# A hybrid attention and RWKV-7 layer on one core: A products on four tiles, the decay's banks ahead of a split, and two constants written on the chip

## The chip, the cores and the metric

The kernel runs on one core of a Trainium2 chip. A core has TensorE (PE in the profile; its weight loads are PEld), VectorE (DVE), ScalarE (ACT), GpSimd (POOL) and SyncE (SP), which here only issues transfers. Each engine runs its own queue in order, and semaphores tie the queues together. The metric is the device time of one execution in microseconds; lower is better. The kernel before took 186.41 us, the median of three runs (186.04 to 188.05).

## The reference

One layer over 256 tokens of width 1024. After an RMS norm, one projection of 1024 to 4224 columns feeds two groups of eight heads of 64 channels. The attention group (q, k, v and a gate) is causal softmax attention with rotary q and k; with 256 tokens its one block holds the whole sequence. The RWKV-7 group has r, k, v, a gate, and two ranks of 64 that give the decay and the learning rate a. Each token mixes with the one before (the shift), and a matrix state runs along the sequence:

```
w_log = -softplus(-(decay_bias + tanh(w_down) @ decay_up)) - 0.5
decay = exp(-exp(w_log));  a = sigmoid(iclr_bias + a_down @ iclr_up)
kk    = k * k_k, normalised per head;  k = k * (1 + (a - 1) * k_a)
sa    = state . (-kk_t)
state = state * decay_t + sa * (kk_t * a_t) + v_t * k_t
y_t   = state . r_t
```

Then a norm per head, a bonus sum(r * k * r_k) * v, both gates, one output projection to 1024 columns, the residual and a last RMS norm. Everything is float32.

## The kernel before

**Projections.** The weights come in 41 pieces of 128 x 2 x 512 (wd with the two ranks, then k, r, v, ga, aq, ak, av, gb with four pieces each, wo with eight). Each piece is split into a high and a low part: SyncE loads it into one of four raw buffers (`load`, L448), ScalarE writes the high part (`split_hi`, L562), GpSimd, or VectorE for a few pieces, subtracts to get the low part (`split_lo`, L530 and L765). TensorE multiplies three times: high by high, high by low, low by high (L1166 to L1168, and L1259, L1260 for k's first pieces). A raw buffer is loaded again when its low part is done.

**Order.** One table, `ORDER` (L77), lists jobs. Every engine walks it and does its own part of each job; an entry `("on", "dve", ...)` is only for the engines that it names. At `("w", b, q)` TensorE does piece q of block b, ScalarE splits the piece four further on, GpSimd subtracts that one, SyncE loads the one four further on. A job that waits holds up what stands behind it in the same queue. Banks of PSUM are handed out in the table's order: projections take banks 0 to 3, all else 4 to 7.

**The recurrence in chunks.** 256 tokens are four chunks of 64; with four pairs of heads that makes 16 units (pair, chunk), the two heads of a pair in partitions 0 to 63 and 64 to 127. `upw` and `upa` project the two ranks up; ScalarE takes tanh of the decay's banks (L633) and turns upa's banks into a and its gain (L639, L644). `decay`: VectorE adds 1 (L869) and takes the running sum inside each chunk by a scan whose factor is a mask with a zero at each chunk's start (L871); ScalarE takes its two exponentials (L650, L651). `gains`, `sq` and `bk1` scale k by them. `kn` and `nT` bring the norms of kk, with tokens on partitions, into `nrm` and `d_neg`.

**A and its inverse.** `A` (L1346) is, for each unit and head, the 64 x 64 product of kr and bk: 32 products. Chunks 0 and 1 go to one bank and chunks 2 and 3 to the next; head par of a pair uses rows 64 par of the array and writes partitions 64 par. VectorE multiplies each bank by `d_neg` into `a_neg` (the tile kk, L970). I + A has to be inverted: SyncE writes `a_neg` to `a_scratch` in memory (`a_out`, L479) and reads the 16 x 16 diagonal blocks back, one per partition (`gather`, L485); ScalarE copies them to PSUM (`neg`, L666), and VectorE inverts them by rows (L833, L836) from unit blocks that it first copies from the constants (L829). `t_out` and `scatter` bring the inverses back into the tiles t_inv and u_inv, and Y1, T1, U1, Y2, U2 double the blocks to 32 and 64, each in two halves of eight units. Then, chunk by chunk, `R` forms the right side (L926 scales it by -1 over the norm), `SA` solves it with u_inv, `St` makes the next state and `Yc` the output.

**What VectorE does in order around the inverse**: `take v` (the shift of v, L793) after the first four rows of the inverse, then the other rows, then the sums of v (L1056, L1062) and `rks` (rk_hl, L951), which the bonus matmuls of TensorE (L1335) wait for. In ScalarE's queue the split of ga's last piece stands ahead of `take v` (pad_a, L626). In SyncE's queue `a_out` stands behind the load of ga's second piece, and the load of ga's last piece behind the gathers.

**Constants.** `const` is one array with 128 rows: the identity is loaded first, all other columns in a second transfer (L472) behind k's last piece. GpSimd starts with memsets of small tiles and then, for k's first two pieces, casts the high part itself (L535).

Of the kernel before, what the change touches and what calls it, by code (L numbers as in the profile page):

```python
# [41 lines left out]
for _name, _n in (("ident", P), ("gram_mask", P), ("head_ind", 32),  # L42
                  ("row_mask", 1), ("lo_rows", 1), ("scan", 2 * SEQ), ("causal", 3 * P), ("cos", TT * HEAD),
                  ("sin", TT * HEAD), ("block_eye", BASE * BASE)):
    CONST[_name] = (_at, _at + _n)
    _at += _n
# [3 lines left out]
for _name, _n in (("mu_r", PAIRS), ("mu_k", PAIRS), ("mu_v", PAIRS), ("mu_w", 1), ("decay_bias", PAIRS),  # L50
# [29 lines left out]
    ("w", "k", 0), ("upw", 0), ("upw", 1), ("upa", 0), ("upa", 1), ("on", "dve", "lo", 4),  # L80
# [90 lines left out]
def hybrid_layer(nc, x, w_blocks, up, const, param, spread, final_gain, a_scratch, t_scratch, out):  # L171
# [6 lines left out]
    with ctx:  # L178
# [50 lines left out]
        head_rk = sb("head_rk", [P, PAIRS, 32])  # L229
        rk_hl = sb("rk_hl", [P, SEQ], f32r)  # L230
# [79 lines left out]
        zeroed = sem("zeroed")  # L310
        drv_done = sem("drv_done")
# [122 lines left out]

        def filled16(bank):
            return bank[:, 0:8 * BASE].rearrange("p (u c) -> p u c", c=BASE)
# [80 lines left out]
        def _(pool):  # L517
# [8 lines left out]
            nc.gpsimd.memset(sav[0:C, :, :, :], 0.0).then_inc(zeroed, 1)  # L526
            def split_lo(n):
# [225 lines left out]
        def _(dve):  # L753
# [70 lines left out]
            def invert(first, last):  # L824
# [3 lines left out]
                if first == 1:  # L828
                    V.tensor_copy(blk[:, 1, :], cn("block_eye")).then_inc(inv_step, 1)  # L829
                    full_bank(dve, ("neg",))  # L830
# [10 lines left out]
            def dve_part(item):  # L841
# [22 lines left out]
                elif kind == "decay":  # L864

                    for j in range(2):
# [4 lines left out]
                        V.tensor_tensor_scan(c, cn("scan"), t, 0.0, ALU.mult, ALU.add).then_inc(cs_done, 1)  # L871
# [39 lines left out]
                elif kind == "nT":  # L911

                    bank = full_bank(dve, item)
                    for cc in range(2):
                        for par in range(2):
                            src = bank[64 * cc:64 * cc + 64, 0:TT * P].rearrange("p (t a s) -> p t a s", a=PAIRS, s=32)
                            dst = nrm[64 * par:64 * par + 64, :].rearrange("p (t b a) -> p t b a", t=TT, b=2)
# [4 lines left out]
                elif kind == "R":  # L922
                    c = a[0]
                    bank = full_bank(dve, item)
                    d = d_neg[:, c * PAIRS:(c + 1) * PAIRS].unsqueeze(2).to_broadcast([P, PAIRS, C])
# [57 lines left out]
                elif kind == "S":  # L983

                    taken(dve, "ak", TT - 1)
                    for h in (2 * a[0], 2 * a[0] + 1):
# [3 lines left out]
                        for t in range(TT):  # L990
                            lo, hi = (0, P) if t == 0 else (P, 3 * P)
                            ins = V.tensor_tensor_reduce(out=pr[:, h % 2, lo:hi], in0=bank[:, lo:hi], in1=cn("causal")[:, lo:hi],
# [165 lines left out]
        def _(pe):  # L1158
# [179 lines left out]
            def a_matrix(half):  # L1338
                bank = free_bank(pe, ("A", half))
                pe.wait_ge(kr_done, 2)  # L1340
                pe.wait_ge(bk_done, 2)
                for n in range(8):
                    c, p = 2 * half + n // PAIRS, n % PAIRS
                    u = p * CHUNKS + c
                    for par in range(2):
                        ins = mm(bank[rows(par), n * C:(n + 1) * C], kr[rows(par), u, 0, :], bk[rows(par), u, 0, :],  # L1346
                                 start=True, stop=True)
                fill(ins, ("A", half))
# [339 lines left out]
```

## Time and profile before

| what | value |
|---|---|
| median of the runs | 186.41 us (186.04 to 188.05) |
| the profiled execution's own time | 185.7 us |
| its span | 183.6 us |
| granted TensorE clock, mean | 0.996 |
| TensorE busy | 173.6 us (95%) |
| TensorE weight loads busy | 151.0 us (82%) |
| VectorE busy | 119.8 us (65%) |
| ScalarE busy | 94.0 us (51%) |
| GpSimd busy | 88.0 us (48%) |
| share of the chain that ended last: TensorE, VectorE, DMA, ScalarE | 61%, 10%, 9%, 7% |

The span is the time between the first and the last record of the profiled execution; the rest of its own time lies around it. Busy time counts a matmul from its start to the modelled end of its result, and matmuls overlap, so a busy TensorE need not stream at its peak. The chain that ended last is followed back from the last instruction; its shares say on which engine the time passed while all else waited or ran beside it.

### The profile page before, as it was taken

How to read it: one execution, taken by the hardware profiler on the slowest of the kernel's cores; microseconds unless marked ns; L12 is line 12 of the kernel's file. 1: busy time of each engine (PE TensorE's matmuls, PEld its weight loads, DVE VectorE, ACT ScalarE, POOL GpSimd, SP SyncE). 2: the span in 40 equal slices, each digit the busy share in tenths (PEclk: the TensorE clock that was granted, in tenths of full speed). 3: DMA queues.
4: the chain of work that ended last, by engine and by line, in shares of the span. 5: the costliest groups of instructions: out<-in, count | busy, mean ns of one | idle time of the engine just before them, and what ended most of it. 6: DMA issues, size and time to landing. Idle time of an engine off the chain costs nothing.

```text
span 183.6 us, 4845 instructions
## 1 busy us (share of the span) xinstructions
PE 173.6 (95%) x1972; PEld 151.0 (82%) x1972; DVE 119.8 (65%) x294; ACT 94.0 (51%) x182; POOL 88.0 (48%) x52
## 2 busy tenths in 40 slices
PE   7899999999999998999998999998999999999980
PEld 6789999899999886888886878796888797888870
DVE  0797758958323899990226859477546869865681
ACT  4794999743427750224635057562624378261342
POOL 4047548999765833036997304522055053654000
PEclk9999999999999999999999999999999999999998
DMA  6999734677278523799565700523003403530033
GB/s 218 305 342 367 265 130 132 200 224 278 48 129 325 187 104 75 193 178 300 171 223 195 226 14 2 138 94 118 2 11 109 118 0 114 187 161 0 4 114 114
DMA packets 14742, 28.08 MB, mean 153 GB/s; under 512 B 7552, under 2 KB 7936, under 8 KB 14720
## 3 DMA queue, kind: packets, MB, share of 16 engines
q1 hardware_dynamic: 14576, 27.57, 47.6%
q8 instruction: 16, 0.26, 0.6%
q10 hardware_dynamic: 144, 0.20, 0.3%
q14 instruction: 6, 0.05, 0.1%
HBM read 25.93 MB, written 1.84 MB: 151 GB/s over the span
## 4 chain that ended last, share of the span: by engine, by line
PE 61%; DVE 10%; DMA 9%; ACT 7%; issue 5%; POOL 3%; SPq 2%; ACTq 0%; DVEq 0%
PE bank L1166 13%; PE bank L1168 12%; PE bank L1167 12%; DMA a_scratch<-kk 4%; DMA w_raw<-in_ga 3%; POOL w_lo L530 3%; PE bank L1387 2%; DMA xt<-in_x 2%; DVE blk L833 2%; ACT w_hi L562 2%; PE bank L1430 2%; SPq L485 2%; DVE blk L836 2%; PE bank L1482 1%; PE bank L1406 1%
## 5 line engine op out<-in xcount | busy, mean ns | idle before, releaser
L530 POOL TENSOR_TENSOR w_lo<-w_raw,w_hi 128x1024 fp32r<-128x1024 f32 x34 | 81.9, 2422 | 71.1 <-ACT w_hi L562 71.1
L562 ACT ACTIVATE w_hi<-w_raw 128x1024 fp32r<-128x1024 f32 x39 | 41.1, 1060 | 32.8 <-DMA w_raw<-in_ak 14.0
L1166 PE MATMUL bank<-u_hi,w_hi 128*128 128x256 f32 x144 | 41.5, 288 | 0.0
L1167 PE MATMUL bank<-u_hi,w_lo 128*128 128x256 f32 x144 | 40.7, 283 | 0.0
L1168 PE MATMUL bank<-u_lo,w_hi 128*128 128x256 f32 x144 | 40.7, 283 | 0.0
L1166 PEld LDWEIGHTS bank<-u_hi,w_hi 128*128 128x128 f32 x144 | 27.6, 191 | 1.1 <-POOL w_lo L530 0.4
L1167 PEld LDWEIGHTS bank<-u_hi,w_lo 128*128 128x128 f32 x144 | 27.6, 192 | 0.0
L1168 PEld LDWEIGHTS bank<-u_lo,w_hi 128*128 128x128 f32 x144 | 27.6, 192 | 0.0
L1166 PE MATMUL bank<-w_hi,u_hi 128*128 128x512 f32 x48 | 19.5, 406 | 0.0
L1167 PE MATMUL bank<-w_hi,u_lo 128*128 128x512 f32 x48 | 18.7, 391 | 0.0
L1168 PE MATMUL bank<-w_lo,u_hi 128*128 128x512 f32 x48 | 18.7, 390 | 0.0
L1166 PE MATMUL bank<-w_hi,y_hi 128*128 128x512 f32 (+1 forms) x40 | 14.3, 357 | 0.0
L1167 PE MATMUL bank<-w_hi,y_lo 128*128 128x512 f32 (+1 forms) x40 | 14.0, 349 | 0.0
L1168 PE MATMUL bank<-w_lo,y_hi 128*128 128x512 f32 (+1 forms) x40 | 13.9, 349 | 0.0
L680 ACT ACTIVATE tmp_a<-tmp_a,amax 128x128 f32<-128x128 f32 (+1 forms) x16 | 7.1, 446 | 7.7 <-DVE amax L997 7.7
L1166 PEld LDWEIGHTS bank<-w_hi,u_hi 128*128 128x128 f32 x48 | 9.0, 188 | 2.0
L1168 PEld LDWEIGHTS bank<-w_lo,u_hi 128*128 128x128 f32 x48 | 9.0, 188 | 1.9
L1167 PEld LDWEIGHTS bank<-w_hi,u_lo 128*128 128x128 f32 x48 | 9.0, 188 | 1.6
L765 DVE TENSOR_TENSOR w_lo<-w_raw,w_hi 128x1024 fp32r<-128x1024 f32 x7 | 9.3, 1339 | 0.0
L1166 PEld LDWEIGHTS bank<-w_hi,y_hi 128*128 128x128 f32 x40 | 7.5, 188 | 1.4 <-issue 0.4
L833 DVE TENSOR_TENSOR blk<-blk,bank 128x1 f32<-128x1 f32 (+14 forms) x15 | 4.5, 301 | 6.2 <-ACT bank L666 5.8
L1167 PEld LDWEIGHTS bank<-w_hi,y_lo 128*128 128x128 f32 x40 | 7.6, 189 | 1.0
(217 smaller groups left out, 315.0 us busy)
## 6 DMA issues: line engine op xcount, KB each, us to landing
w_raw<-in_wo SPq DMA_DIRECT2D x8, 512.0 KB, 3.6
w_raw<-in_k SPq DMA_DIRECT2D x4, 512.0 KB, 6.2
w_raw<-in_r SPq DMA_DIRECT2D x4, 512.0 KB, 5.1
w_raw<-in_v SPq DMA_DIRECT2D x4, 512.0 KB, 4.4
w_raw<-in_ga SPq DMA_DIRECT2D x4, 512.0 KB, 6.3
w_raw<-in_aq SPq DMA_DIRECT2D x4, 512.0 KB, 7.9
w_raw<-in_ak SPq DMA_DIRECT2D x4, 512.0 KB, 4.9
w_raw<-in_av SPq DMA_DIRECT2D x4, 512.0 KB, 5.7
```

Source lines behind the costliest of these rows:

```text
L485: sp.dma_start(blk[u0:u0 + UNITS, 0, :].rearrange("u (i j) -> u i j", i=BASE), a_scratch[row:row + BASE, :, col:col + BASE].rearrange("i u ...
L530: nc.gpsimd.tensor_tensor(w_lo[n % SLOTS][:, :, :], w_raw[n % RAW_SLOTS][:, :, :], w_hi[n % SLOTS][:, :, :].bitcast(f32), ALU.subtract).th ...
L562: A(w_hi[n % SLOTS][:, :, :], w_raw[n % RAW_SLOTS][:, :, :], ACT.Copy).then_inc(hi_done, 1)
L680: A(pr[:, h % 2, lo:hi], pr[:, h % 2, lo:hi], ACT.Exp, scale=HEAD ** -0.5, bias=amax[:, h, 1, t:t + 1], accum_out=amax[:, h, 2, t:t + 1]). ...
L765: V.tensor_tensor(w_lo[n % SLOTS][:, :, :], w_raw[n % RAW_SLOTS][:, :, :], w_hi[n % SLOTS][:, :, :].bitcast(f32), ALU.subtract).then_inc(l ...
L833: V.tensor_tensor(prod[:, 0:i, 0:i], T_tr[:, 0:i, 0:i], neg[:, i:i + 1, 0:i].to_broadcast([P, i, i]), ALU.mult).then_inc(inv_step, 1)
L836: V.tensor_reduce(T_in[:, i, 0:i], prod[:, 0:i, 0:i], AX.X, ALU.add).then_inc(inv_step, 1)
L1166: mm(out, a_hi, b_hi, start=first, stop=False, skip_group_check=True)
L1167: mm(out, a_lo, b_hi, start=False, stop=False, skip_group_check=True)
L1168: return mm(out, a_hi, b_lo, start=False, stop=last, skip_group_check=True)
L1387: ins = mm(both[par][:, p * P:(p + 1) * P], bk[rows(par), u, :, :].rearrange("p s c -> p (s c)"), kr[rows(par), u, :, :].rearrange("p s c ...
L1430: ins = mm(bank[rows32(par, b), n * BASE:(n + 1) * BASE], lhs(par, b, u), rhs(par, b, u), start=True, stop=True)
```

## The change

Four things change.

1. **A on four tiles.** The 32 products are issued with even and odd chunks in turn: even chunks go to the first bank, odd ones to the second, and for odd chunks the head in rows 64 par writes partitions 64 (1 - par). So four products that follow each other use the four 64 x 64 quarters of the array. The units of an odd chunk stand with their two heads exchanged from `nrm` on; `R` and `SA` address them by `rows_of` and `place_of`, and a half of the block doubling is now the even or the odd chunks.
2. **ScalarE's order.** `("w", "k", 0)`, at which ScalarE splits r's first piece, comes for ScalarE alone behind `upw`; the other engines have it where it was.
3. **Two constants on the chip.** GpSimd writes the scan's mask (a tile of its own, 128 x 512) and the unit blocks with four memsets; VectorE's scan waits for a new semaphore, and its copy of the unit blocks goes.
4. **Fewer constants.** The mask, the unit blocks and one of three parts of the causal mask leave the second constants transfer: 1570 columns before, 674 now.

```diff
-                  ("row_mask", 1), ("lo_rows", 1), ("scan", 2 * SEQ), ("causal", 3 * P), ("cos", TT * HEAD),
-                  ("sin", TT * HEAD), ("block_eye", BASE * BASE)):
+                  ("row_mask", 1), ("lo_rows", 1), ("causal", 2 * P), ("cos", TT * HEAD),
+                  ("sin", TT * HEAD)):
...
-    ("w", "k", 0), ("upw", 0), ("upw", 1), ("upa", 0), ("upa", 1), ("on", "dve", "lo", 4),
+    ("on", "pe sp pool", "w", "k", 0), ("upw", 0), ("upw", 1), ("on", "act", "w", "k", 0), ("upa", 0), ("upa", 1), ("on", "dve", "lo", 4),
...
+        def rows_of(c, par):
+            at = 64 * (par ^ c % 2)
+            return slice(at, at + 64)
+
+        def place_of(c):
+            return c % 2 * TT + c // 2
...
+            nc.gpsimd.memset(scan[:, :], 1.0).then_inc(ones_in, 1)
+            nc.gpsimd.memset(blk[:, 1, :], 0.0).then_inc(ones_in, 1)
+            pool.wait_ge(ones_in, 2)
+            nc.gpsimd.memset(scan[:, :].rearrange("p (a b) -> p a b", b=C)[:, :, 0:1], 0.0).then_inc(scan_done, 1)
+            nc.gpsimd.memset(blk[:, 1, 0:BASE * BASE:BASE + 1], 1.0).then_inc(inv_step, 1)
...
-                    V.tensor_copy(blk[:, 1, :], cn("block_eye")).then_inc(inv_step, 1)
...
-                        V.tensor_tensor_scan(c, cn("scan"), t, 0.0, ALU.mult, ALU.add).then_inc(cs_done, 1)
+                        dve.wait_ge(scan_done, 1)
+                        V.tensor_tensor_scan(c, scan[:, :], t, 0.0, ALU.mult, ALU.add).then_inc(cs_done, 1)
...
-                            dst = nrm[64 * par:64 * par + 64, :].rearrange("p (t b a) -> p t b a", t=TT, b=2)
+                            dst = nrm[rows_of(cc, par), :].rearrange("p (b t a) -> p t b a", t=TT, b=2)
...
-            def a_matrix(half):
-                bank = free_bank(pe, ("A", half))
+            def a_matrix():
+
+                both = [free_bank(pe, ("A", odd)) for odd in range(2)]
                 pe.wait_ge(kr_done, 2)
                 pe.wait_ge(bk_done, 2)
                 for n in range(8):
-                    c, p = 2 * half + n // PAIRS, n % PAIRS
-                    u = p * CHUNKS + c
-                    for par in range(2):
-                        ins = mm(bank[rows(par), n * C:(n + 1) * C], kr[rows(par), u, 0, :], bk[rows(par), u, 0, :],
-                                 start=True, stop=True)
-                fill(ins, ("A", half))
+                    t, p = n // PAIRS, n % PAIRS
+                    for odd in range(2):
+                        c = 2 * t + odd
+                        u = p * CHUNKS + c
+                        for par in range(2):
+                            ins = mm(both[odd][rows_of(c, par), n * C:(n + 1) * C], kr[rows(par), u, 0, :], bk[rows(par), u, 0, :],
+                                     start=True, stop=True)
+                        if n == 7:
+                            fill(ins, ("A", odd))
...
-                taken(pe, "U2", c // 2)
+                taken(pe, "U2", c % 2)
...
-                        ins = mm(both[par][0:C, p * C:(p + 1) * C], u_inv[rows(par), c * PAIRS + p, :], r_neg[rows(par), p, :],
+                        ins = mm(both[par][0:C, p * C:(p + 1) * C], u_inv[rows_of(c, par), place_of(c) * PAIRS + p, :], r_neg[rows_of(c, par), p, :],
```

ScalarE's instructions around the up-projection, before (w_hi and w_raw are a piece's high part and raw buffer, thw the decay's tanh, banks 4 and 5 upw, bank 6 upa):

```order
L616 ACTIVATE wd<-wd 64x256
L562 ACTIVATE w_hi4<-w_raw0 128x1024
L562 ACTIVATE w_hi0<-w_raw1 128x1024
L633 ACTIVATE thw<-bank4,drv 128x256 x2
L633 ACTIVATE thw<-bank5,drv 128x256 x2
L639 ACTIVATE bank6<-bank6,drv 128x256 x2
```

and now:

```order
L631 ACTIVATE wd<-wd 64x256
L577 ACTIVATE w_hi4<-w_raw0 128x1024
L648 ACTIVATE thw<-bank4,drv 128x256 x2
L648 ACTIVATE thw<-bank5,drv 128x256 x2
L577 ACTIVATE w_hi0<-w_raw1 128x1024
L654 ACTIVATE bank6<-bank6,drv 128x256 x2
```

The split of r's first piece (w_hi0) moved behind the four tanh of the decay.

TensorE around A, before (bank5 is nT, bank6 and bank7 the two banks of A, bank3 r's projection):

```order
L1167 MATMUL bank0<-u_hi,w_lo2 128x256
L1168 MATMUL bank0<-u_lo,w_hi2 128x256
L1316 MATMUL bank5<-cst,thw 128x128 x2
L1346 MATMUL bank6<-bk,kr 64x64 x16
L1346 MATMUL bank7<-bk,kr 64x64 x16
L1166 MATMUL bank3<-u_hi,w_hi3 128x256
```

and now, with the last two rows repeated until both banks have their 16 products:

```order
L1182 MATMUL bank0<-u_hi,w_hi2 128x256
L1183 MATMUL bank0<-u_hi,w_lo2 128x256
L1184 MATMUL bank0<-u_lo,w_hi2 128x256
L1332 MATMUL bank5<-cst,thw 128x128 x2
L1365 MATMUL bank6<-bk,kr 64x64 x2
L1365 MATMUL bank7<-bk,kr 64x64 x2
```

The banks alternate every two products; before, the first bank was full when the second was begun.

GpSimd's start now (sav is its last memset of before, the casts are k's first two pieces):

```order
L536 MEMSET sav 64x1024
L537 MEMSET scan 128x512
L538 MEMSET blk 128x256
L540 MEMSET scan 128x8
L541 MEMSET blk 128x16
L550 CAST w_hi<-w_raw 128x1024 x2
L545 ISA
L545 TENSOR_TENSOR w_lo<-w_raw,w_hi 128x1024 x6
```

Four memsets have come between sav and the first cast; the rows on either side are those of before.

## Rows read from the trace of the kernel before

**Rows 1.** what the matmuls of TensorE waited for: total us, times, longest.
```profile
PE bank L1335 <- DVE rk_hl L951: 0.6, 1, 0.6
```

**Rows 2.** chain of waits, 36 to 76 us: start us, us, what.
```profile
36.81 2.35 POOL w_lo L530
...
39.17 0.33 SPq L459
...
39.62 7.79 DMA a_scratch<-kk
...
51.23 4.87 DMA w_raw<-in_ga
...
57.09 0.83 ACT pad_a L626 x2
...
58.35 1.26 DVE v L793 x3
...
68.95 0.49 DVE rk_hl L951
...
69.58 0.71 PE bank L1335 x4
```

**Rows 3.** chain of waits, whole span, before 36 us.
```profile
26.23 1.04 ACT cs L651
...
32.47 0.95 ACT w_hi L562
...
33.49 2.43 POOL w_lo L530
```

**Rows 4.** timeline, ScalarE: start us, us, what, idle before and its releaser.
```profile
16.58 1.04 ACT L562 ACTIVATE w_hi<-w_raw 128x1024 fp32r<-128x1024 f32 x1
...
18.56 1.06 ACT L562 ACTIVATE w_hi<-w_raw 128x1024 fp32r<-128x1024 f32 x1 [0.94 <-DMA w_raw<-in_r]
...
19.53 1.55 ACT L633 ACTIVATE thw<-bank,drv 128x256 f32<-128x256 f32 x4
...
20.95 0.82 ACT L639 ACTIVATE bank<-bank,drv 128x256 f32<-128x256 f32 x2
...
25.26 1.07 ACT L650 ACTIVATE pinc<-cs 128x1024 f32<-128x1024 f32 x1
```

**Rows 5.** matmul lines: ns min/median/max, first and last start us, forms.
```profile
L1299 PE MATMUL bank<-wd,up_sb x16: 376/376/480, 17.0 to 18.6; 64*128 64x256 f32 x16
...
L1308 PE MATMUL bank<-rn,cst x8: 376/379/403, 32.6 to 32.9; 128*32 128x256 f32 x8
...
L1346 PE MATMUL bank<-bk,kr x64: 218/218/267, 36.5 to 38.3; 64*64 64x64 f32 x64
```

**Rows 6.** L1308's matmuls in a stretch: us, PE busy (count), clock, DMA.
```profile
32.62:32.82 0.20, 0.20 (x4) 1.00 0.90 306
```

**Rows 7.** timeline, VectorE, A's second bank.
```profile
38.60 0.69 DVE L970 TENSOR_TENSOR kk<-bank,d_neg 128x512 f32<-128x512 f32 x1 [0.24 <-PE bank L1346]
```

**Rows 8.** timeline, VectorE and GpSimd, the decay.
```profile
19.70 2.41 POOL L530 TENSOR_TENSOR w_lo<-w_raw,w_hi 128x1024 fp32r<-128x1024 f32 x1 [2.22 <-ACT w_hi L562]
...
20.38 2.01 DVE L869 TENSOR_SCALAR thw<-thw 128x512 f32<-128x512 f32 x1 [1.30 <-ACT thw L633]
...
23.57 0.40 DVE L869 TENSOR_SCALAR thw<-thw 128x512 f32<-128x512 f32 x1
...
24.00 1.23 DVE L871 TENSOR_TENSOR_SCAN cs<-cst,thw 128x512 f32<-128x512 f32 x1
```

**Rows 9.** timeline, TensorE, start of k's third piece.
```profile
20.91 0.28 PE L1166 MATMUL bank<-u_hi,w_hi 128*128 128x256 f32 x1
...
21.03 0.28 PE L1167 MATMUL bank<-u_hi,w_lo 128*128 128x256 f32 x1
```

**Rows 10.** timeline, GpSimd, first cast and a memset of 128x512.
```profile
9.89 1.04 POOL L535 CAST w_hi<-w_raw 128x1024 fp32r<-128x1024 f32 x1 [7.50 <-DMA w_raw<-in_k]
...
52.07 0.54 POOL L549 MEMSET cs<- 128x512 f32 x1
```

More of the change, by code:

```diff
@@ L229, in hybrid_layer @@
         head_rk = sb("head_rk", [P, PAIRS, 32])
+        scan = sb("scan", [P, 2 * SEQ])
         rk_hl = sb("rk_hl", [P, SEQ], f32r)
@@ L310, in hybrid_layer @@
         zeroed = sem("zeroed")
+        ones_in = sem("ones_in")
+        scan_done = sem("scan_done")
         drv_done = sem("drv_done")
@@ L924, in dve_part @@
                     bank = full_bank(dve, item)
-                    d = d_neg[:, c * PAIRS:(c + 1) * PAIRS].unsqueeze(2).to_broadcast([P, PAIRS, C])
+                    d = d_neg[:, place_of(c) * PAIRS:(place_of(c) + 1) * PAIRS].unsqueeze(2).to_broadcast([P, PAIRS, C])
                     empty(V.tensor_tensor(r_neg[:, :, :], pairs_v(bank), d, ALU.mult), item)
@@ L991, in dve_part @@
                             lo, hi = (0, P) if t == 0 else (P, 3 * P)
-                            ins = V.tensor_tensor_reduce(out=pr[:, h % 2, lo:hi], in0=bank[:, lo:hi], in1=cn("causal")[:, lo:hi],
+                            mask = cn("causal")[:, P:2 * P] if t == 0 else cn("causal")
+                            ins = V.tensor_tensor_reduce(out=pr[:, h % 2, lo:hi], in0=bank[:, lo:hi], in1=mask,
                                                          scale=1.0, scalar=-3.0e38, op0=ALU.add, op1=ALU.max,
@@ L1481, in right_side @@
                     p, par = h // 2, h % 2
-                    ins = mm(bank[rows(par), p * C:(p + 1) * C], lr[:, c % 2, h, 0:C], sav[:, c % 2, h, :],
+                    ins = mm(bank[rows_of(c, par), p * C:(p + 1) * C], lr[:, c % 2, h, 0:C], sav[:, c % 2, h, :],
                              start=(p == 0), stop=(c == 0), skip_group_check=True)
@@ L1487, in right_side @@
                         p, par = h // 2, h % 2
-                        ins = mm(bank[rows(par), p * C:(p + 1) * C], kr[rows(par), p * CHUNKS + c, 0, :],
+                        ins = mm(bank[rows_of(c, par), p * C:(p + 1) * C], kr[rows(par), p * CHUNKS + c, 0, :],
                                  state[rows(par), c % 2, p, :], start=False, stop=True, skip_group_check=True)
@@ L1574, in _ @@
                 elif kind == "A":
-                    a_matrix(*args)
+                    if args[0] == 0:
+                        a_matrix()
                 elif kind in ("qT", "kT"):
@@ L1638, in constants @@
     put("row_mask", r % (2 * BASE) < BASE)
-    put("scan", (np.arange(2 * SEQ) % C != 0)[None, :])
     causal = np.where(i[None, :] <= i[:, None], 0.0, -1e30)
-    put("causal", np.concatenate([causal, np.zeros((P, P)), causal], 1))
+    put("causal", np.concatenate([np.zeros((P, P)), causal], 1))
     inv = 1.0 / (np.float32(10000.0) ** (np.arange(0, HEAD, 2, dtype=np.float32) / np.float32(HEAD)))
@@ L1647, in constants @@
     put("sin", sin2.reshape(TT, P, HEAD).transpose(1, 0, 2).reshape(P, -1))
-    put("block_eye", np.eye(BASE).reshape(1, -1))
     return a
```

## The prediction

> **What bounds the kernel now.** The page's first part, in the table above, has TensorE busy for 95% of the span, so I read its waits next: they are few and short, and the one that this change can reach is the start of the bonus matmuls (L1335), where TensorE stood for 0.6 us until VectorE had written rk_hl [rows 1]. The third view is the chain of waits, followed back from there [rows 2]. TensorE's bonus at 69.58 waits for rk_hl; VectorE comes to rk_hl only after v's shift (58.35) and the whole blockwise inversion, which its queue holds ahead of it; v's shift waits for ScalarE's pad_a at 57.09, which stands in ScalarE's queue behind the split of ga's last piece, whose load SyncE could issue only at 51.23, after the eight gathers; and these waited for the write of a_scratch, 39.62 to 47.41. That write stands in SyncE's queue behind a weight load, issued at 39.17 when GpSimd's subtraction (36.81, 2.35 long) had freed the raw buffer. In front of that the chain is ScalarE's: cs at 26.23, a split at 32.47, then GpSimd at 33.49 [rows 3]. So between 26 and 70 us two tracks run side by side: TensorE's own stream, and this chain; the chain arrives 0.6 us later. Time taken off TensorE before 69 us only lengthens its wait there; time taken off the chain is what counts, as long as it is at most 0.6 us more than what TensorE gains.
>
> **A on four tiles.** Each of the 32 products, L1346, is two recorded passes, 64 in all, started from 36.5 to 38.3 [rows 5]: 1.8 / 63 = 29 ns from one to the next, on two tiles, so 58 ns for a round of two. Would four tiles run at once? No row has this very arrangement. The up-projection, L1299, has two tiles of 64 rows and 256 columns: 16 passes, 17.0 to 18.6, so 7 steps in 1.6 us, 0.23 us a round of two [rows 5]; the norms, L1308, have four tiles that share all rows: all four passes are in flight from 32.62 on [rows 6], and the first and last start of eight lie 0.3 us apart [rows 5], so a round of four costs what a round of two does. A quarter of 0.23 is 58 ns, as A has it: a round's length goes with its columns, not with its tiles. I take 58 ns for a round of four, 16 rounds, 0.93 us and 0.22 for the last pass: 1.15 instead of 1.8 + 0.22 = 2.05, **0.9 us less on TensorE**. Ends: 0.9 less if four overlap; nothing if they take turns in pairs; 1.9 more if sharing rows leaves each weight load exposed (rivals).
>
> What of it reaches the end? TensorE would come to the bonus at 69.58 - 0.6 - 0.9 = 68.1 and wait there. On the chain, A's last bank now releases VectorE's second multiply at 38.60, 0.69 long, done at 39.29 [rows 7], while SyncE is not through with the load issued at 39.17 (0.33 long) before 39.5 [rows 2]: the write does not wait for A today. With both banks full at 37.6 the two multiplies would end at about 39.0. Alone this part is worth **0**; it keeps A out of the way when the load in front moves earlier.
>
> **ScalarE's order.** Before, the queue is: split of k's last piece (16.58), then r's first split, held 0.94 us by its load until 18.56, then the four tanh of the decay from 19.53, then the gains' banks from 20.95 [rows 4]. After, the four tanh come first. Their banks set the start: the last up-projection pass starts at 18.6 and lasts 0.38 [rows 5], so the second bank is full at 19.0; the first pair is done by then, the second takes half of 1.55, to 19.8; the split takes 19.53 - 18.56 = 0.97, to 20.75; the gains' banks start there instead of at 20.95. **0.2 us** of the 0.94 is won, the rest turns into a wait for TensorE. Bounds: 0 if the second bank is 0.2 late, 0.3 if the tanh keep the pitch of (20.95 - 19.53) / 4 = 0.36.
>
> Is it kept? pinc (25.26) needs ScalarE free and VectorE's second scan, which ended at 24.00 + 1.23 = 25.23 [rows 4, 8]; with ScalarE 0.2 earlier both must hold by 25.06. VectorE gains more: its first add, 128x512, took 2.01 us because it lay under GpSimd's subtraction (19.70 to 22.11); the same add took 0.40 at 23.57, with GpSimd idle [rows 8]. Now GpSimd's subtraction of r's first piece waits for the later split and starts near 20.9, when the first add and scan are over. The second scan runs to 22.2 if VectorE is served first, or waits until GpSimd ends at 23.3 and runs to 24.6. Either is before 25.06.
>
> Behind GpSimd's later subtraction (it ends at 23.3, or 24.6 after the scan) stand TensorE's r pieces and SyncE's load of v's first piece. TensorE starts k's third piece at 20.9, and two pieces of 24 matmuls, 0.12 apart [rows 9], keep it until 26.7; v's first piece is split only at 32.47. Both have 2 us or more in hand, so I cost the move at nothing; were the first cover gone, 1 us of delay would show on TensorE at 26.7.
>
> So cs, the split at 32.47, GpSimd at 33.49, its subtraction ending at 39.16, the load at 39.17 and the write at 39.62 all come 0.2 earlier, and everything from the gathers to the bonus with them.
>
> **Mask and unit blocks.** GpSimd gets four memsets. One of 128x512 took 0.54 us [rows 10]; 128x256 is half of it and the two narrow ones are less, so 1.1 us at most. They stand in front of its first cast, at 9.89, which had waited 7.50 us for its load [rows 10]. They cost 0; without that cover it would be 1.1. SyncE's second constants load shrinks from 1570 to 674 columns, and VectorE drops one copy of 256 columns; VectorE's work on both sides is not on the chain, since ScalarE is what pinc then waits for. 0. The new places in nrm, d_neg, r_neg and u_inv keep every instruction's size and order: 0. SA of chunk 1 now needs the second half of U2 instead of the first; that half stands in the table a block ahead of it: 0.
>
> **Sum.** Span 183.6 - 0.2 = 183.4; with the 2.1 us around it 185.5 on the scale of the profiled execution (185.7); that one lies 0.7 under the median of the runs shown (186.41), so **186.2**.
>
> **Rivals.**
> - *More comes through than the chain allows.* If the write or the ga load, which share the DMA engines with two weight loads, come out 0.7 us or more shorter when they move, TensorE's 0.9 shows in full: 186.41 - 0.9 - 0.1 = 185.4. For: the write took 7.79 us, and what set that no row tells. Against: the loads around it move by the same 0.2.
> - *Four tiles take turns in pairs.* A stays at 2.05; the multiply then ends at 39.29 as before, and the write can still go at 39.42: 186.2 again. That is this part not doing what it says; the time does not tell it, the rows of A do.
> - *A becomes slower, and the kernel with it.* If a pass may not load its weights while another tile on the same rows streams, each round shows a load as well; the longest load that hides today under a round of two is 58 ns, so each of the 64 passes costs up to 58 instead of 29: A ends 1.9 us later, at about 40.4, the multiply after it at 41.1, and the write goes 1.6 late: 188.0. It decides as soon as A takes longer than now, since the multiply's end at 39.29 is then what SyncE waits for. Against: four tiles on shared rows did overlap in the norms [rows 6]; for: their loads have 32 columns, A's 64. The Trainium skill, "TensorE: Matmul & The Clock Gate", Part 3 (What overlaps and what doesn't), says that a weight load overlaps running matmuls only when the row group differs. By that rule this rival's 188.0 would be the time; the trace does not bear it out, since the norms' loads, on all rows, did not hold their four passes apart.
> - *The decay loses its race for nothing.* VectorE's second add is ready near 20.6, GpSimd's subtraction near 20.9. Should the add be late, it lies under the subtraction as the first one did (2.01 against 0.40): add to 23.7, scan to 25.0, at pinc's start; 0.2 us of further delay takes the gain away: 186.4. The Trainium skill, "SBUF — State Buffer", SBUF: two separate sides, calls the port pair that VectorE and GpSimd share an exclusive lock for a whole instruction. The 2.01 against 0.40 agrees; by it the move of the subtraction shifts the wait from the first add to the second add or scan, and this rival's 186.4 is what would follow at worst.
>
> **Chances and range.** A measurement here tells about 1% (1.9 us) from no change. Forecast 0.58, pairs 0.12 (same time), lost race 0.10, more comes through 0.12, slower A 0.08. The likeliest is 186.2. The cases within 0.9 us of it hold most; the runs of the kernel before lie from 186.04 to 188.05, so a median can come out half a microsecond or more away by itself. From 185.0 (the full gain and 0.4 of scatter) to 187.3 leaves out most of the slower A and a tail on either side. Faster by over 1% would need 184.5: 0.05. Slower by over 1%, 188.3: the slower A with scatter, and a TensorE clock that falls in a longer wait before the bonus, which no wait of this trace did: 0.06. The rest, 0.89, is no change.
>
> **What would show each step.** A: 64 passes from first to last start within 1 us, or 1.8. ScalarE: the decay's tanh from about 18.1, r's first split at 19.8, the gains at 20.75, pinc at 25.06. GpSimd: four memsets done before 4 us; its subtraction from 20.9. VectorE: first add near 0.4. SyncE: the write at 39.4, the gathers' last at 51.0. TensorE: the wait before the bonus grown from 0.6 to about 1.3 us, and the bonus 0.2 earlier; from there the same work in the same time. The prediction is wrong if the bonus moves by 0.5 or more either way, if the write's length changes, or if anything behind the bonus shifts against it.

## The result, and the profile after

The changed kernel takes 185.0 us (median of 20 runs, 183.20 to 186.69) where the kernel before, beside it, took 186.25: a ratio of 0.9929 [0.9903, 0.9956], 1.3 us faster. The forecast was 186.2: the 0.7% lie within the 1% that it called no change, and 185.0 is the lower end of its range, but of the 1.3 us it saw 0.2. Two further groups of runs gave 0.9944 [0.9899, 0.9988] and 0.9918 [0.9883, 0.9954]. Ratios here and below compare the runs in the fast state alone, medians are of all runs.

The profiled execution took 185.35 us, with a span of 183.3. From its page, the busy row and the chain that ended last, for the last rows of the table of before:

```profile
PE 173.7 (95%) x1972; PEld 150.7 (82%) x1972; DVE 119.5 (65%) x293; ACT 93.9 (51%) x182; POOL 89.7 (49%) x56
...
PE 92%; DVE 3%; issue 2%; ACT 1%; POOL 0%; DVEq 0%; ACTq 0%; POOLq 0%
```

Busy times are as before. The chain is not: in this view the way through a_scratch is gone from it, though that way still sets the start of the bonus, as the rows below show. ScalarE's timeline, which answers [rows 4]:

```profile
16.54 1.04 ACT L577 ACTIVATE w_hi<-w_raw 128x1024 fp32r<-128x1024 f32 x1
18.16 1.70 ACT L648 ACTIVATE thw<-bank,drv 128x256 f32<-128x256 f32 x4 [0.58 <-PE bank L1315]
19.75 1.06 ACT L577 ACTIVATE w_hi<-w_raw 128x1024 fp32r<-128x1024 f32 x1
20.70 0.81 ACT L654 ACTIVATE bank<-bank,drv 128x256 f32<-128x256 f32 x2
...
24.87 1.12 ACT L665 ACTIVATE pinc<-cs 128x1024 f32<-128x1024 f32 x1
```

The tanh wait 0.58 for TensorE instead of for r's load; the gains start at 20.70 (20.95 before). VectorE and GpSimd there, for [rows 8] and [rows 10]:

```profile
2.33 0.52 POOL L537 MEMSET scan<- 128x512 f32 x1
...
3.20 0.13 POOL L541 MEMSET blk<- 128x16 f32 x1
...
19.03 0.43 DVE L883 TENSOR_SCALAR thw<-thw 128x512 f32<-128x512 f32 x1 [0.15 <-ACT thw L648]
...
20.89 2.41 POOL L545 TENSOR_TENSOR w_lo<-w_raw,w_hi 128x1024 fp32r<-128x1024 f32 x1 [3.61 <-ACT w_hi L577]
...
21.07 3.31 DVE L886 TENSOR_TENSOR_SCAN cs<-scan,thw 128x512 f32<-128x512 f32 x1
```

The first add takes 0.43 instead of 2.01; the slowness has moved to the second scan, 3.31 instead of 1.23, which lies under GpSimd's subtraction and still ends (24.38) ahead of pinc. A's matmul line (ns min/median/max, first and last start), for [rows 5]:

```profile
L1365 PE MATMUL bank<-bk,kr x64: 218/218/267, 36.3 to 37.3; 64*64 64x64 f32 x64
```

Its 64 passes start within 1.0 us (1.8 before). SyncE, VectorE and TensorE at the places of [rows 2], by their timelines:

```profile
39.29 0.36 SPq L489 DMA_DIRECT2D a_scratch<-kk  x1
...
46.05 1.32 SPq L495 DMA_DIRECT2D blk<-a_scratch  x3
...
67.42 0.48 DVE L966 SCALAR_TENSOR_TENSOR rk_hl<-wd,cst,bank 128x256 fp32r<-128x256 f32 x1
...
67.58 0.39 PE L1184 MATMUL bank<-w_lo,u_hi 128*128 128x512 f32 x1
68.05 0.71 PE L1351 MATMUL bank<-rk_hl,spread_sb 128*128 128x256 f32 x4
```

The write is issued 0.33 earlier but ends 1.36 earlier, 46.05 against 47.41: 6.75 us long instead of 7.79. The bonus starts at 68.05 instead of 69.58, in both traces 0.63 after rk_hl. TensorE's own last pass ahead of it starts at 67.58, and these passes come 0.23 apart, so TensorE alone could have begun the bonus at 67.81 (68.87 before): the chain still holds it up, by 0.24 instead of 0.71. The list of TensorE's waits (total us, times, longest) has no such row any more, because that pass's modelled end covers the wait:

```profile
PE bank L1570 <- POOL r L530: 1.2, 1, 1.2
PE bank L1450 <- issue: 0.8, 1, 0.8
PE bank L1460 <- issue: 0.5, 1, 0.5
PE bank L1407 <- DVE sav L1078: 0.5, 1, 0.5
```

So 1.53 us are won at the bonus, here all by the chain, and in this execution most of it is lost behind it: the span is only 0.3 shorter. "issue" rows are time in which TensorE waited for nothing that the profile shows; 1.3 us of them stand in the bursts of small matmuls of the block doubling (0.6 us before).

### The profile page after: what moved, and what is told of

The parts are those of the page before. It is cut to its first block, busy times and chain, and to the rows that moved or that the text cites. A ratio compares the mean times of both kernels' runs of the same rounds, so it can differ in the third digit from the quotient of the medians.

```text
span 183.3 us, 4850 instructions
## 1 busy us (share of the span) xinstructions
PE 173.7 (95%) x1972; PEld 150.7 (82%) x1972; DVE 119.5 (65%) x293; ACT 93.9 (51%) x182; POOL 89.7 (49%) x56
## 3 DMA queue, kind: packets, MB, share of 16 engines
HBM read 25.47 MB, written 1.84 MB: 149 GB/s over the span
## 4 chain that ended last, share of the span: by engine, by line
PE 92%; DVE 3%; issue 2%; ACT 1%; POOL 0%; DVEq 0%; ACTq 0%; POOLq 0%
PE bank L1182 21%; PE bank L1183 19%; PE bank L1184 19%; PE bank L1570 3%; PE bank L1407 2%; PE bank L1450 2%; PE bank L1502 1%; PE bank L1426 1%; PE bank L1275 1%; PE bank L1460 1%; PE bank L1540 1%; PE bank L1315 1%; PE bank L1251 1%; PE bank L1276 1%; PE bank L1417 1%
## 5 line engine op out<-in xcount | busy, mean ns | idle before, releaser
L1008 DVE CUSTOM_DVE_ANT_0 tmp_a<-bank,cst 128x128 f32<-128x128 f32 (+1 forms) x16 | 5.1, 354 | 5.9 <-PE bank L1419 5.9
L1041 DVE TENSOR_TENSOR cs<-bank,cs 128x128 f32<-128x128 f32 x2 | 0.6, 291 | 12.4 <-PE bank L1450 12.4
```

## Experiments

Three questions: which part brings the gain, by which way, and what takes it back. Bonus is the start of the bonus matmuls; r wait is ScalarE's wait for r's first load; norms is TensorE's wait for ScalarE's rn at the norms' matmuls; "rest" is span minus bonus. "Own" is when TensorE's own stream could have begun the bonus: the start of its last pass before it plus 0.23, the distance of these passes. "Stalls" are the waits of 0.2 us or more put down to issue in the bursts of the block doubling. One trace each, us; ratios are to the kernel before on the same chip.

| kernel | r wait | norms | A starts | write | rk_hl | own | bonus | rest | stalls | ratio |
|---|---|---|---|---|---|---|---|---|---|---|
| before | 0.94 | 0 | 36.48 | 7.8 | 68.95 | 68.87 | 69.58 | 114.0 | 0.6 | 1 |
| before, again | 2.43 | 1.5 | 37.92 | 7.1 | 69.31 | 70.30 | 70.32 | 114.4 | 1.0 | 1.0018 |
| A alone | 1.90 | 1.0 | 37.72 | 6.8 | 69.40 | 69.20 | 70.03 | 113.2 | 0 | 0.9919 |
| constants alone | 0.54 | 0 | 36.46 | 7.0 | 68.24 | 68.86 | 68.87 | 114.5 | 0.7 | 0.9954 |
| order alone | none | 0 | 36.34 | 7.3 | 68.11 | 68.73 | 68.74 | 115.5 | 1.7 | 0.9941 |
| order alone, again | none | 0 | 36.57 | 7.4 | 68.84 | 68.97 | 69.46 | 114.0 | 0.5 | 0.9973 |
| order and constants | none | 0 | 36.31 | 7.2 | 67.72 | 68.69 | 68.71 | 113.5 | 0 | 0.9938 |
| A and order | none | 0 | 36.46 | 6.1 | 66.79 | 67.92 | 67.94 | 113.3 | 0 | 0.9923 |
| A and order, again | none | 0 | 36.53 | 6.2 | 67.18 | 68.01 | 68.01 | 114.1 | 0.3 | 0.9932 |
| all (the change) | none | 0 | 36.33 | 6.7 | 67.42 | 67.81 | 68.05 | 115.2 | 1.3 | 0.9929 |
| all, again | none | 0 | 36.37 | 6.8 | 67.70 | 67.83 | 68.33 | 116.7 | 1.3 | 0.9944 |
| all, third | none | 0 | 36.45 | 7.1 | 68.01 | 67.91 | 68.64 | 113.6 | 0 | 0.9918 |

In each row the bonus starts, to within 0.02, at the later of two times: TensorE's own, and rk_hl plus 0.62 to 0.63, when the chain comes. In "order alone" and "constants alone" both come together; in all three rows of the change the chain is the later.

### The parts alone

Each is the change's own edit without the others:

```diff
 A alone:          a_matrix() on both banks, rows_of(), place_of()
 order alone:      ("on", "pe sp pool", "w", "k", 0), ("upw", 0), ("upw", 1), ("on", "act", "w", "k", 0)
 constants alone:  the four memsets, "causal" of 2 * P columns, no "scan" and "block_eye" in the load
```

> Before with only the products of A on four tiles; ScalarE's order and the constants are those of before. Theory 1 (the chain over the a_scratch write decides at about the length that the one profile of before shows, 7.8 us): TensorE saves 0.95 us at A and waits it out ahead of the bonus, wait 1.5 us, time unchanged (ratio 0.999 to 1.001). Theory 2 (the write is as a rule nearer to the 6.75 us of the changed kernel, and 7.8 was a draw, so that TensorE's own stream decides up to the bonus): most of A's saving shows, 0.6 to 1.0 us (ratio 0.9945 to 0.997). Theory 3 (the gain comes from the constants or the order, A is worth nothing): unchanged.

> Before with only ScalarE's order changed: the decay's tanh ahead of r's first split. The write should be issued about 0.25 us earlier. Theory 1: 0.25 us faster (ratio 0.9985). Theory 2: TensorE's stream decides, 0 to 0.2 us faster (ratio 0.999 to 1.0). Theory 3 (order): 1 us or more (0.995).

> Before with only the mask and the unit blocks written by GpSimd and the smaller constants load. Theories 1 and 2: 0 (ratio 0.999 to 1.001), since the four memsets end before 4 us, ahead of a cast that waits for its load until 9.9, and the load that shrinks is on no chain. Theory 3 (constants): 0.5 us or more faster (0.997).

> The changed kernel without A's four tiles. Theory 1: 0.25 us faster than before (0.9985), the rest of the change's gain is A's share once the write is short. Theory 2: 0 to 0.3 us faster (0.9985 to 1.0), A is worth about 1 us of the 1.3. Theory 3: nearly the whole 1.3 us (0.993).

Measured: 0.9919 [0.9878, 0.9961], 0.9941 [0.9906, 0.9976], 0.9954 [0.9912, 0.9996] and 0.9938 [0.9903, 0.9973]. Every part alone gives about 1 us, and together they give little more: they don't add up. A look at ScalarE says why for two of them. The order takes away the wait for r's first load; the smaller load of constants, which runs ahead of r's on the queue, shortens it to 0.54 in its one trace. Both act on one wait. What A alone is worth isn't settled: its interval is wide, and its trace has r's load late (1.90) and TensorE waiting at the bonus for the chain, 0.8 us after its own time of 69.20.

### The kernel before, once more, and A with the order

> The kernel before, unchanged, for a second trace of it. The theory of varying loads: the write to a_scratch takes something between 6.7 and 7.8 us (five traces so far: 7.79, 6.75, 6.8, 7.3, 7.0, 7.2) and ScalarE's wait for r's first load something between 0.5 and 1.9; the bonus begins where the later of the chain and TensorE's own stream puts it, 69.0 at the earliest. The rival, that the write of this kernel is always near 7.8 because of what lies on its queue: again 7.6 to 7.9, wait 0.9, bonus at 69.5. Time 1.00 of itself, no difference that the interval excludes.

> A on four tiles and ScalarE's new order, with the large load of constants and without GpSimd's memsets. If order and load of constants cure the same exposure to r's first load, the constants add nothing once the order is changed: 185.1, ratio 0.993 as of the whole change, gains at 20.7, A 1.1 us, bonus at 67.9 to 68.3. The rival, that the smaller load of constants is worth something by itself: 185.6 to 185.8, ratio 0.995 to 0.997.

> A on four tiles and the new order, with the large load of constants, beside the changed kernel on one chip: if the smaller load is worth nothing once the order is changed, the same time within 0.4 us, the gains at 20.7 to 20.9, the bonus at 67.8 to 68.3. If it is worth something: 0.5 us or more slower than the changed kernel.

The second trace of before (1.0018 [0.9986, 1.0050]) explains the order's part. ScalarE's row, and TensorE's longest wait:

```profile
20.03 1.06 ACT L562 ACTIVATE w_hi<-w_raw 128x1024 fp32r<-128x1024 f32 x1 [2.43 <-DMA w_raw<-in_r]
```

```profile
PE bank L1308 <- ACT rn L657: 1.5, 1, 1.5
```

The wait that I had read as 0.94 is 2.43 here, above the 1.9 expected, and the decay behind it in the queue is so late that TensorE itself stands 1.5 us for the norms; A starts at 37.92 instead of 36.48, and TensorE's own time at the bonus is 70.30 instead of 68.87. With the order changed, no trace has this wait, and A starts between 36.2 and 36.6 whatever r's load does. A and order without the constants gave 0.9923 [0.9884, 0.9962] and, beside the whole change (0.9918) on one chip, 0.9932 [0.9887, 0.9977]; medians 184.51 and 184.68. Once the order is there, the constants are worth nothing that these runs can tell.

### An unread load ahead of r's first load

```diff
 sp.dma_start(cst[:, P:N_CONST], const[:, P:N_CONST]).then_inc(s_const, 16)
+sp.dma_start(extra[:, :], const[:, 0:512]).then_inc(s_extra, 16)
```

> The kernel before with one more load of 256 KB on SP's queue, behind the constants and ahead of r's first load; nobody reads it. Theory: what the new order cures is ScalarE standing at r's first load ahead of the decay's tanh; then the load lands later by 0.6 to 1.0 us (256 KB at the 250 to 430 GB/s of the page's row), ScalarE's wait is 2.3 to 3.3, and the kernel is 0.5 to 1.2 us slower than before, ratio 1.003 to 1.006. Rival: the wait is covered (the chain has room, only the length of the a_scratch write or the stalls of TensorE's instructions make the difference): ratio 0.998 to 1.002.

> The changed kernel with the same unread load of 256 KB ahead of r's first load. Theory: ScalarE has the tanh ahead of r's split, so the load may land up to 19.8 us without delaying anything; the gains stay at 20.7 to 20.9 or move by what the load passes 19.8, time as of the changed kernel within 0.3 us, ratio 0.991 to 0.995. Rival (the size of the load of constants is what counts, whatever the order): 0.5 to 1.2 us slower than the changed kernel, ratio 0.996 or more.

Before with it: 1.0049 [1.0009, 1.0088], slower. ScalarE's split of r, which waits for the load, in that kernel, and then what ScalarE does in the changed kernel with the same load:

```profile
20.43 1.06 ACT L566 ACTIVATE w_hi<-w_raw 128x1024 fp32r<-128x1024 f32 x1 [2.44 <-DMA w_raw<-in_r]
```

```profile
19.72 1.06 ACT L581 ACTIVATE w_hi<-w_raw 128x1024 fp32r<-128x1024 f32 x1
...
20.68 0.81 ACT L658 ACTIVATE bank<-bank,drv 128x256 f32<-128x256 f32 x2
```

Before: bonus at 70.70, the latest of all. That wait is no longer than the 2.43 of before without the load, so it is the ratio, not this one trace, that shows a cost of the load. The changed kernel: 0.9968 [0.9928, 1.0008] beside 0.9944 of the change itself on that chip (medians 184.96 and 185.28), gains at 20.68, bonus at 67.78. Its ratio lies in the rival's band, but the intervals overlap and the trace shows nothing late. The exposure to r's load belongs to the old order.

### The order alone beside the change

> ScalarE's new order alone, once more, beside the changed kernel on one chip: the difference of the two is what A on four tiles is worth once r's load no longer holds ScalarE. TensorE's stream decides at the bonus: bonus at 68.7 without a wait, against 67.7 to 68.1 in the changed kernel, so 0.6 to 1.0 us slower than that, ratio 0.994 to 0.997. If the chain decides there in both: the same bonus within 0.3 us, the same time.

> The changed kernel once more, for a second trace and beside the other two on one chip. If the stretch behind the bonus varies by TensorE's instruction stalls whatever the kernel: bonus at 67.7 to 68.1, from there to the variance matmuls 90.0 to 92.0, and a time like that of A with the new order, ratio 0.989 to 0.994. If the stalls belong to this kernel's own arrangement: the 0.8 us stall in the first inversion again, 91.5 to 92.3 for the stretch, and 0.5 to 1 us slower than A with the new order on the other chip stood.

0.9973 [0.9931, 1.0015] against 0.9944 [0.9899, 0.9988]: 0.3% between them, as forecast in size, but not beyond the intervals, and the medians of all runs (185.08 and 185.28) stand the other way. So the time does not show A's worth; the traces do. In the three traces with the new order and without A's four tiles TensorE's own time is 68.69 to 68.97, in the five with them 67.81 to 68.01: 0.9 earlier, about what A itself is shorter by. In the three of the change the chain is later than that, by 0.24, 0.5 and 0.7, so not all of it shows at the bonus.

### A's passes run twice

```diff
-for n in range(8):
+for m in range(16):
+    n = m % 8
...
-        if n == 7:
+        if m == 15:
```

> The changed kernel with A's 64 passes on four tiles run twice (the second time over the first, the same values), so that A takes 2.2 us again as before the change. Theory one, A lies on TensorE's own stream, which decides at the bonus: the bonus 0.7 to 1.0 later than in the changed kernel, 68.6 to 69.0, and 0.6 to 1.0 us slower than it. Theory two, what counts is the layout of A and with it a shorter write (6.1 to 6.8 us in five traces with the four tiles, 7.0 to 7.8 in seven without): the write stays at 6.1 to 6.8. Theory three, the write is shorter because TensorE and the engines behind it are 1 us further while it runs: the write goes back to 7.0 to 7.5.

The layout of the change with A's old length. Bonus at 68.87, inside the band of theory one, by TensorE's own stream (its passes come 0.23 apart); the chain comes at the same time:

```profile
68.63 0.39 PE L1184 MATMUL bank<-w_lo,u_hi 128*128 128x512 f32 x1
68.87 0.71 PE L1351 MATMUL bank<-rk_hl,spread_sb 128*128 128x256 f32 x4
```

The write took 5.9 us, which speaks against theory three; but it also started 1.0 behind the load in front instead of 0.45, so it is not the same write. What makes the write last 5.9 to 7.1 us with four tiles (eight traces) and 7.0 to 7.8 without (seven) stays open: in the four traces that I compared (before, order again, the change, A and order), the loads around it are issued at the same distances. It matters: had the chain stayed where the order alone has it (bonus at 68.7 or later), A's 0.9 would have been waited out, as the prediction said. The time is much worse than any theory said: 189.0, 1.0116 [1.0041, 1.0191]. TensorE's row, then its windows (us, busy and count, granted clock, DMA share, GB/s):

```profile
91.94 1.22 PE L1377 MATMUL bank<-cst,rn 128*128 128x128 f32 x5 [1.50 <-issue]
```

```profile
89.00:90.00 1.00, 1.00 (x113) 1.00 0.75 205
90.00:91.00 1.00, 0.44 (x3) 1.00 0.50 164
91.00:92.00 1.00, 0.06 (x1) 0.81 0.84 266
92.00:93.00 1.00, 1.00 (x6) 0.50 0.68 242
93.00:94.00 1.00, 1.00 (x4) 0.50 0.56 201
94.00:95.00 1.00, 1.00 (x4) 0.50 0.92 303
```

TensorE stands 1.5 us behind a burst of 128 small matmuls, then the granted clock is 0.50, the lower level of 1.2 GHz, for some three microseconds: 1.5 us of standing and as much again from the clock. In five of six runs the mean clock was 0.987 to 0.989, as in this one. The last section shows why the stall moved here.

### Taking load off the chain

The write in four pieces that leave out the halves that nobody reads; and the write ahead of the gate's load in SyncE's queue:

```diff
-sp.dma_start(a_scratch, a_neg).then_inc(s_a_out, 16)
+for g in range(4):
+    r0, c0 = 32 * g, 32 * (g % 2)
+    sp.dma_start(a_scratch[r0:r0 + 32, :, c0:c0 + 32], a_neg[r0:r0 + 32, :, c0:c0 + 32]).then_inc(s_a_out, 16)
...
-    ("w", "v", 1), ("a_out",),
+    ("a_out",), ("w", "v", 1),
```

> The kernel before with the write to a_scratch in four pieces, which leave out the halves that nobody reads (half the bytes). If the chain alone sets the bonus and TensorE has room behind it: a write of 4 to 5 us takes 2 to 3 us off the path, time 183.5 to 184.5. If TensorE's own stream ends almost with the chain: bonus at 68.7 to 69.0 with no wait there, 0.5 to 0.9 us faster and no more, 185.7 to 186.1. If the write is as long however few bytes it has (the load on the queue sets it): 7 us or more, no difference.

> The changed kernel with the write to a_scratch in four pieces, half the bytes. If TensorE's stream and the chain end together at the bonus in the changed kernel: the bonus 0 to 0.4 us earlier than 68.05 at TensorE's own pace, 0 to 0.4 faster than the changed kernel, 184.7 to 185.1, ratio 0.991 to 0.993. If the chain is still what decides there: bonus 1.5 to 2.5 earlier, 183 to 184. If four pieces load the queue more than their bytes save: later gathers, 185.5 or more.

> The changed kernel with the write to a_scratch issued ahead of the gate's load of 512 KB instead of 0.45 us behind it. The write begins at 38.9 to 39.0 and takes 3 to 5 us, so the chain has 2 us or more of room. If TensorE's own stream decides at the bonus: bonus at 67.7 without any wait, 0 to 0.4 faster than the changed kernel. If the chain still decided there as a rule: 0.5 us or more. If the gate's load, 0.4 later, becomes what the second half waits for: slower than the changed kernel by 0.3 or more.

> The changed kernel, beside the two variants of it on the same chip. By the other traces: bonus at 67.7 to 68.3, write 6.1 to 6.8 us, 1.0 to 1.5 us faster than before; the spread of its times by stalls of TensorE's instructions behind the bonus, 0 to 3 us.

> The kernel before with the write to a_scratch issued ahead of the gate's load. The chain gets 2 to 3 us of room, so TensorE's own stream decides at the bonus. Theory: that stream is late in this kernel because of r's first load (ScalarE waits 0.9 to 2.4 us for it, and TensorE then 0.9 to 1.5 at L1308 for the norms) and because of A's 2.1 us: bonus at 69.0 to 70.4 with no wait there, 0 to 0.6 us faster than before, ratio 0.997 to 1.000. Rival, the chain's write is what the change really shortened: bonus at 68 to 68.5, 1.0 us or more faster, ratio 0.994 or less.

> The changed kernel with the write issued ahead of the gate's load, on a second chip. Bonus at 67.7 to 68.0 without a wait; 2.0 to 2.6 us faster than before, ratio 0.986 to 0.990, that is 0.3 to 0.9 under the changed kernel's. If its better time on the other chip was only a lucky draw of the stalls: ratio 0.992 to 0.994 as of the changed kernel.

The quarters hardly shorten the way: from the first issue to the gathers 6.7 us before and 6.1 after the change. That does not tell whether the bytes set the write's length: SyncE needs 2.8 and 3.1 us to issue the four pieces (0.36 for the one write), and that takes up what they save. Ratios 1.0021 [0.9985, 1.0058] and 0.9890 [0.9830, 0.9950], the last from six runs.

The write put first does shorten it, to 4.0 and 3.4 us in the changed kernel and 5.1 in the one before. SyncE in the changed kernel with it:

```profile
39.01 0.33 SPq L489 DMA_DIRECT2D a_scratch<-kk  x1
39.39 2.33 SPq L469 DMA_DIRECT2D w_raw<-in_ga  x2
42.99 3.77 SPq L495 DMA_DIRECT2D blk<-a_scratch  x8
```

The gathers follow 4.0 us behind the write's issue, and rk_hl is at 64.43, 3 us earlier than in the change; the bonus is at 67.91 without a wait, on the second chip at 68.08. So TensorE's own stream decides there. In the kernel before, the same edit gives 0.9961 [0.9922, 0.9999] and a bonus at 70.20, with TensorE's waits

```profile
PE bank L1550 <- POOL r L520: 1.2, 1, 1.2
PE bank L1308 <- ACT rn L657: 1.1, 1, 1.1
```

and none at the bonus, r wait 2.04: with about 2 us off the chain (rk_hl at 67.25), the old order still makes TensorE late by way of the norms. That decides against a gain that came through the write alone. The ratio itself lies between the theory's band and the rival's.

The changed kernel with the write first is the best version: 0.9868 [0.9823, 0.9913] beside 0.9918 [0.9883, 0.9954] of the change on one chip (medians 183.74 and 184.68), and 0.9883 [0.9834, 0.9932] on a second. It beats the kernel before clearly. It has six runs on each chip. Against the change the intervals overlap. Its medians are 0.9 lower on the first chip, more than the 0 to 0.4 expected; the gain over it at the bonus is 0 to 0.7 us, what the chain cost in the traces of the change.

## Why the prediction was wrong

- **A on four tiles.** The size was right: 0.9 us forecast, 36.3 to 37.3 instead of 36.5 to 38.3 measured, and 0.9 off TensorE's own time at the bonus. The Trainium skill, "TensorE: Matmul & The Clock Gate", Part 3 (What overlaps and what doesn't), would have made A slower, since two tiles share each half of the rows; the row of L1365 differs from it, 64 passes started within 1.0 us. The worth at the bonus, **0**, was wrong, but for a reason outside A. TensorE's own time moved from 68.80 (mean of three traces with the order) to 67.90 (five with both), and A run twice put it back to 68.86. That shows at the bonus only because the chain comes earlier too, at 68.05 on the mean instead of 68.85; the write is shorter with A on four tiles, and why stays open.
- **ScalarE's order: the step that failed first.** Each row behind it came as written: tanh 18.16 (18.1), split 19.75 (19.8), gains 20.70 (20.75), pinc 24.87 (25.06). But the step said "0.2 us of the 0.94 is won", as though 0.94 were the wait. It was the shortest of the six that the old order showed with the full load of constants (0.94, 1.84, 1.90, 2.04, 2.43, and 2.44 with the unread load). From 1.84 to 2.44 us the wait costs TensorE 0.9 to 1.5 at the norms, in front of A; the profiled execution has 0 there and took 185.7 where the median is 186.4. I passed over that 0.7 as the profile's distance from the median; I infer, without a run that shows it by itself, that it was part of what the change removes. In the order alone the ratios are 0.9941 and 0.9973, about 1.1 and 0.5 us, where the step had 0.2.
- **The path through the write.** "All come 0.2 earlier" held to its issue (39.29) and no further: the write was 6.75 long. The rival *more comes through than the chain allows* is nearest to what happened, with its condition (a write 0.7 us shorter) and its 185.4 against 185.0; I gave it 0.12. Its 0.9 for A came about, but it had only 0.1 for the order. I had one value of the write, 7.79, which was the longest of all traces, and made it the bound.
- **GpSimd's subtraction and the race.** 20.89 (20.9), first add 0.43, second scan held until GpSimd was done, no cost. In the order alone the second add lost the race (2.56 us, scan to 24.9) and pinc started at 24.94 all the same: the lost-race rival happened, at a price of 0. The Trainium skill's exclusive lock ("SBUF — State Buffer", SBUF: two separate sides) agrees with the row: the scan, begun 0.18 after GpSimd's 2.41 us of subtraction, took 2.08 more.
- **Mask and unit blocks.** Memsets done by 3.3 us, 0, as said. Constants as 0: right beside the new order as far as the runs tell, wrong alone (0.9954), where r's wait was 0.54 in the one trace.
- **Pairs and slower A**: fell with A's row. The price of the slower A had also misread the loads: "the longest load that hides today" is put at 58 ns, where A's weight loads last 129 to 135 ns in the trace of before. **Behind the bonus** "the same work in the same time": the rest varies by 3.5 us over the traces (113.2 to 116.7). Less the stalls it is 113.2 to 113.9, but for the one row where the clock fell as well.

So the step that failed is the size of two terms taken from one execution: r's wait, 0.2 us of worth where the order gave 1.0 at the bonus (mean 69.95 in two traces of before, 68.97 in three with the order), and the write, whose 7.79 left A's 0.9 no room, where A gave about 0.8 (68.19, the mean of five with both). That makes 1.8 together, from few traces each, where the three groups of runs show 1.0 to 1.5. The stalls behind the bonus differ between the traces by as much as what is missing; that they hide it wasn't shown by itself. The forecast's 186.2 was not far from the time because it took little off, not because its path was right.

## What to carry to other kernels

Before a wait on a transfer is priced, know that one profile gives one draw of it: look whether the profiled execution stands above or below the median, and what an in-order queue would do with a later landing. Moving ready work ahead of a wait on a load can be worth the load's whole spread, not only what the one profile shows. Work out each track's own arrival from the pitch of its instructions; a list of waits can leave out a wait that lies under a modelled end. And where two tracks end within 0.7 us of each other, price both at their best and worst before calling a saving on one of them worth nothing. Where an engine stalls with no wait listed, count its instructions up to the stall in several traces: a number that stays the same points at how they arrive.

## What the runs showed of the hardware

TensorE can stand 0.2 to 1.5 us in or just behind bursts of small matmuls with no wait that the profile shows. The traces point at what it lacks. Counted over all its recorded instructions, weight loads included, every such stall in all 20 traces stands ahead of number 1730, 1986 or 2242, which are 256 apart. With A run twice, 128 more instructions stand in front, and number 1986 is no longer in the burst but in the matmuls behind it: there the stall was. The page lists 16 packets of a queue of their own, 16 KB each, for the 4071 recorded instructions, so one packet to about 256:

```profile
q8 instruction: 16, 0.26, 0.6%
```

Behind each of these stalls TensorE goes on 1.2 to 1.5 us after the end of such a packet. So I read the stalls as TensorE waiting for its next instructions, which a burst (113 passes and as many loads in 1 us with A run twice) uses up faster than the packets bring them; no run changed the packets to test it. The places are fixed by the count; whether one of them stalls, and how long, differs from execution to execution.

Three traces (A twice 1.5, the change again 1.3, before in quarters 1.3) had the granted clock at the lower level from just ahead of the stall's end, or up to 2 us behind it. In the change again, in windows of TensorE:

```profile
94.00:95.00 1.00, 0.00 (x0) 1.00 0.88 287
...
97.00:98.00 1.00, 1.00 (x4) 0.50 0.70 238
98.00:99.00 1.00, 1.00 (x4) 0.50 0.32 123
99.00:100.00 1.00, 1.00 (x4) 0.50 0.03 12
```

Each of these three stalls so cost its own length and about as much again. Not every stall does: before again had 1.5 us of waiting at the norms and a stall of 1.0, the order alone a stall of 1.1, and the clock stayed at 1.00 until the last matmuls were done.
